# A two-layer diffusion backbone on one core: conditioning pieces loaded without waiting for room, the first norm and the first two tiles by thirds

## What was changed

- Loads: the whole input comes first, then the spatial weights (wsraw), then the eight conditioning pieces in the order 0, 3, 1, 4, 2, 5, 6, 7, each into a buffer of its own, so that none waits for room; then two weight units, and the spatial bias (bsb), which so far came near the start. The pieces of the next conditioning tiles (adv, adu) wait until the eight are used.
- Input: TensorE transposes it into the six banks of the two PSUM sets instead of the two small transpose banks, and the spatial weights after it.
- Squares: ScalarE squares thirds of the tokens (384) between its copies, and GpSimd adds them (it has the function boundary() for this already, used between the later layers), in place of VectorE. TensorE sums each third with one matmul against ones, N=384.
- Conditioning: pieces 0, 1, 2 go through VectorE's products and TensorE's sums. Pieces 3 to 7 are multiplied on TensorE with the conditioning vectors as the weights (two columns wide) and the piece as the moving operand (N=256, eight matmuls a piece); the result is a row for each vector, which ScalarE copies to SBUF and TensorE transposes back in ten small transposes.
- Norm and tiles: the first norm runs by thirds, and third_in_jobs, so far used between layers, computes the first two v jobs side by side, third by third; both conditioning sums of the first turn come behind both jobs.

The diff, without the placing of wsraw in whi's second half and the new semaphores:

```diff
--- before.py
+++ after.py
@@ -49,12 +49,16 @@
 ADA = 6 * DT
 SH1, SC1, G1, SH2, SC2, G2 = (n * DT for n in range(6))
 ADA_HEAD = 2 * DT
+
+HEAD_ORDER = (0, 3, 1, 4, 2, 5, 6, 7)
+HEAD_SUMS = 3
 UNIT = 1024
 
 R_COND, R_BIAS = 0, 2 * DT
 V_N1, V_N2, V_AV, V_QG, V_KVG, V_FG, V_END = 0, 16, 32, 48, 52, 54, 62
 
-T0_PROBS = 4 + 2 * NB + 3 * GT + 6 + 4
+T0_HEAD = 8
+T0_PROBS = T0_HEAD + 3 * GT + 6 + 4
 SWAP = [(p + 16) % 32 for p in range(32)]
...
@@ -180,9 +185,12 @@
         rest = pre_at + 64
         wide = [P, DT, TOK]
 
-        self.xin, self.aldr, self.rowsa, self.rowsb, self.wsraw = region(
-            rest, ("xin", [P, NB, D], F32), ("aldr", [P, 4, 2 * UNIT], F32),
-            ("rowsa", [P, P], F32), ("rowsb", [P, P], F32), ("wsraw", [P, GROUPS, P], F32))
+        self.xin, = region(rest, ("xin", [P, NB, D], F32))
+        head = [P, 2 * UNIT]
+        ald = region(rest + NB * D * 4, *((f"aldr{n}", head, F32) for n in range(6)))
+        self.rowsa, self.rowsb = region(rest + NB * D * 4 + 6 * 2 * UNIT * 4,
+                                        ("rowsa", [P, P], F32), ("rowsb", [P, P], F32))
+        self.wsraw, = region(whi_at + UNIT * 4, ("wsraw", [P, GROUPS, P], F32))
 
         self.hhi, self.hlo, self.ghi, self.glo = region(
             rest, ("hhi", wide, F32R), ("hlo", wide, F32R),
@@ -194,6 +202,11 @@
         self.wst, self.bsb, self.vld, = region(
             late, ("wst", [P, GROUPS, P], F32), ("bsb", [P, GROUPS, P], F32), ("vld", [P, 2, TOK], F32))
         self.adu, = region(late + 2 * UNIT * 4 + 2 * TOK * 4, ("adu", [P, 2, UNIT], F32))
+
+        ald += region(late + 2 * UNIT * 4, ("aldr6", head, F32))
+        ald += region(late + 2 * UNIT * 4 + 2 * TOK * 4, ("aldr7", head, F32))
+        self.aldr = {n: ald[q] for q, n in enumerate(HEAD_ORDER)}
+        self.adr = ald[1]
 
 
         self.early = region(late + 2 * UNIT * 4 + 2 * TOK * 4, ("early0", [P, 2, UNIT], F32R))
@@ -209,7 +222,7 @@
             rest, ("qah", [P, QT, TOK], F32R), ("qal", [P, QT, TOK], F32R), ("cs", [P, 2, TOK], F32))
 
         self.pa, = region(acc_at + TOK * 4, ("pa", [P, 2, 2, 2, P], F32))
-        self.pah, = region(tmp_at + 2 * TOK * 4, ("pah", [P, 4, 2, 2, P], F32))
+        self.pah, = region(tmp_at, ("pah", [P, HEAD_SUMS, 2, 2, P], F32))
         self.csk, = region(acc_at, ("csk", [P, 2, TOK], F32))
 
         self.qnh, self.qnl, self.qrp, self.kth, self.ktl, self.vh, self.vl = region(
...
@@ -401,23 +418,20 @@
         for b in range(NB):
             src = d["x_prompt"][0] if b == 0 else d["x_sample"][0, (b - 1) * P:b * P, :]
             sp.dma_start(k.xin[:, b, :], src).then_inc(k.in_loaded[b], 16)
-            if b == 0:
-                sp.dma_start(k.wsraw[:], d["a_w_s"][0].rearrange("g p q -> p g q")).then_inc(k.ws_loaded, 16)
-                sp.dma_start(k.bsb[:].rearrange("p g q -> p (g q)"),
-                             d["a_b_s"].rearrange("l g q -> l (g q)").partition_broadcast(P)
-                             .rearrange("p a n -> p (a n)")).then_inc(k.ws_loaded, 16)
+        sp.dma_start(k.wsraw[:], d["a_w_s"][0].rearrange("g p q -> p g q")).then_inc(k.ws_loaded, 16)
 
         first = d["ada_w"][0].rearrange("(k p) n -> p k n", p=P)
-        for n in range(ADA_HEAD // 2):
-            if n >= 4 and n % 2 == 0:
-                sp.wait_ge(k.al_used, (n - 2) // 2)
-            elif n >= 4:
-                sp.wait_ge(k.al_summed, (n - 3) // 2)
-            sp.dma_start(k.aldr[:, n % 4, :].rearrange("p (k c) -> p k c", k=DT),
-                         first[:, :, n * 256:n * 256 + 256]).then_inc(k.al_loaded[n % 4], 16)
+        for n in HEAD_ORDER:
+            sp.dma_start(k.aldr[n][:].rearrange("p (k c) -> p k c", k=DT),
+                         first[:, :, n * 256:n * 256 + 256]).then_inc(k.al_loaded[n], 16)
         w_in = d["a_w_in"][0]
         self.in_unit(w_in, AW)
         self.in_unit(w_in, AW + P)
+        sp.dma_start(k.bsb[:].rearrange("p g q -> p (g q)"),
+                     d["a_b_s"].rearrange("l g q -> l (g q)").partition_broadcast(P)
+                     .rearrange("p a n -> p (a n)")).then_inc(k.bs_loaded, 16)
+        sp.wait_ge(k.al_used, ADA_HEAD // 2)
+        sp.wait_ge(k.al_summed, HEAD_SUMS)
 
         slots = [[w[:, u, :] for u in range(2)] for w in (k.adv, k.adu)]
         for h in range(2):
@@ -430,7 +444,7 @@
             self.in_unit(w_in, h * P)
         sp.wait_ge(k.ad_summed, self.V.n)
         self.ada_job(2, 0)
-        sp.wait_ge(k.sq_used, DT + GT)
+        sp.wait_ge(k.sq_used, GT)
         with repeat(sp, GT // 2 - 1, (self.U, 4), (self.V, 4)) as i:
             self.mixer_turn(i, False)
         self.mixer_turn(GT // 2 - 1, True)
@@ -646,7 +660,7 @@
                 self.mean_square(0)
         self.U.step(2)
 
-    def third_in_jobs(self):
+    def third_in_jobs(self, early=True):
 
         k, nc, J = self.k, self.nc, self.J
         self.unit_ready()
@@ -661,17 +675,21 @@
                         self.eng.wait_ge(k.lo3_ready, 24 * self.N + 8 * t + m + 1)
                     elif t == 0 and m == 0:
                         self.unit_ready(1)
-                        self.eng.wait_ge(k.freed[J.odd(1)], J.half(1))
+                        if early:
+                            self.eng.wait_ge(k.freed[J.odd(1)], J.half(1))
                         ps.append(k.sets[J.odd(1)])
-                    wh, wl = (k.early[u][:, p, m * P:(m + 1) * P] for p in range(2))
+                    if early:
+                        wh, wl = (k.early[u][:, p, m * P:(m + 1) * P] for p in range(2))
+                    else:
+                        wh, wl = self.weight(self.U.odd(u), m * P)
                     for p, (w, x) in enumerate(((wh, k.hhi), (wh, k.hlo), (wl, k.hhi))):
                         last = nc.tensor.matmul(ps[u][:, t, 0:CH], w, x[:, m, third(t)],
                                                 start=(m == 0 and p == 0), stop=(m == DT - 1 and p == 2))
                     if t == 2 and m == DT - 1:
                         self.close(last)
-                if t == 0 and n == 3:
+                if early and t == 0 and n == 3:
                     self.mean_square(1)
-            if t == 0:
+            if early and t == 0:
                 self.mean_square(2)
         self.U.step(2)
         self.N += 1
@@ -740,36 +758,36 @@
         pe.wait_ge(k.rows_loaded, 16 * 9)
         self.turn([k.rowsa[0:2 * DT + 2 * ADA, :]])
         self.turn([k.rowsb[0:V_END, :]])
-        pe.wait_ge(k.ws_loaded, 32)
-        for n in range(2):
-            self.turn([k.wsraw[:, 4 * n + g, :] for g in range(4)])
         for b in range(NB):
             pe.wait_ge(k.in_loaded[b], 16)
             for n in range(2):
-                self.turn([k.xin[:, b, (4 * n + f) * P:(4 * n + f + 1) * P] for f in range(4)])
+                g = 2 * b + n
+                if g >= 6:
+                    pe.wait_ge(k.x_free[n], g // 2 - 2)
+                out = k.sets[g // 3 % 2][:, g % 3, :]
+                for f in range(4):
+                    last = nc.tensor.transpose(out[:, f * P:(f + 1) * P],
+                                               k.xin[:, b, (4 * n + f) * P:(4 * n + f + 1) * P], k.ident[:])
+                last.then_inc(k.x_turned, 1)
+        pe.wait_ge(k.ws_loaded, 16)
+        for n in range(2):
+            self.turn([k.wsraw[:, 4 * n + g, :] for g in range(4)])
         pe.wait_ge(k.ones_set, 1)
-        self.Q.step(DT)
-        self.statistics()
-        pe.wait_ge(k.freed[0], 1)
-        pe.wait_ge(k.t_free[0], 1)
-        ps = k.sets[0]
-        for n in range(0, ADA_HEAD // 2, 2):
-            pe.wait_ge(k.al_loaded[n % 4], 16 * (n // 4 + 1))
-            for u in range(2):
-                for i in range(DT):
-                    c = 4 * n + 2 * u
-                    last = nc.tensor.matmul(ps[:, 0, c:c + 2],
-                                            k.aldr[:, n % 4, i * 256 + u * P:i * 256 + (u + 1) * P],
-                                            k.cond[:, i, :], start=(i == 0), stop=(i == DT - 1))
-            last.then_inc(k.al_used, 1)
-        for n in range(1, ADA_HEAD // 2, 2):
-            pe.wait_ge(k.al_summed, n // 2 + 1)
-            for u in range(2):
-                for c in range(2):
-                    o = 4 * n + 2 * u + c
-                    last = nc.tensor.matmul(ps[:, 0, o:o + 1], k.pah[:, n // 2, u, c, :], k.ones[:, 0:1],
-                                            start=True, stop=True)
-            last.then_inc(k.al_used, 1)
+        for n in range(2):
+            pe.wait_ge(k.x_free[n], NB)
+        self.head_rows(3)
+        self.mean_square(0)
+        self.head_rows(4)
+        self.head_sums(0)
+        self.mean_square(1)
+        self.head_rows(5)
+        self.head_sums(1)
+        self.mean_square(2)
+        self.head_rows(6)
+        self.head_rows(7)
+        self.head_sums(2)
+        pe.wait_ge(k.al_rows, 3)
+        self.turn([k.adr[0:2, j * P:(j + 1) * P] for j in range(ADA_HEAD - 2 * HEAD_SUMS)], 2)
```

(184 more changed lines are left out.)

## The computation

```python
def _rms_norm(x, g):
    return x * lax.rsqrt(jnp.mean(x * x, axis=-1, keepdims=True) + EPS) * g

def _modulate(h, shift, scale):
    return h * (1 + scale) + shift

def _chunk_mlp(h, w_in, v_g, w_s, b_s, w_out):      # w_in: 1024 x 4096
    z = gelu(h @ w_in)
    u, v = jnp.split(z, 2, axis=-1)
    v = _rms_norm(v, v_g).reshape(B, L // CHUNK, CHUNK, A_GROUPS, A_GROUP_DIM)
    s = jnp.einsum('gpq,bnqgc->bnpgc', w_s, v) + b_s.T[:, :, None]
    return (u * s.reshape(B, L, A_WIDTH)) @ w_out

# layer i; cond is c_ctx for the context tokens and c for the latent ones
mod = silu(cond) @ ada_w[i] + ada_b[i]               # ada_w[i]: 1024 x 6144
sh1, sc1, g1, sh2, sc2, g2 = jnp.split(mod, 6, axis=-1)
h = _modulate(_rms_norm(x, norm1_g[i]), sh1, sc1)
x = x + g1 * _chunk_mlp(h, ...)
x = x + g2 * _swiglu(_modulate(_rms_norm(x, norm2_g[i]), sh2, sc2), ...)
```

## The kernel as it stood

| | before |
|---|---|
| median time of the program (3 runs) | 3549.28 us (3548.8 to 3552.91) |
| the profiled execution's own time | 3565.53 us |
| its span | 3564.0 us |
| TensorE busy over the span | 3288.0 us (92%) |
| VectorE busy | 1801.0 us (51%) |
| ScalarE busy | 946.7 us (27%) |
| GpSimd busy | 132.5 us (4%) |
| mean granted TensorE clock | 0.954 |
| in 0 to 120 us of the span: TensorE, VectorE, ScalarE busy | 74.5, 77.7, 46.3 us |
| granted clock in the six stretches of 20 us | 1.00, 0.80, 0.59, 0.50, 0.66, 0.85 |

### Profiler output for the unedited kernel

One profiled execution on the slowest core, in us unless ns is written; L12 is line 12 of the kernel. 1 busy time (PEld: TensorE's weight loads), 2 busy tenths in 40 slices (PEclk: granted clock), 3 DMA queues, 4 the chain that ended last, 5 costly groups with the idle time before them and its releaser, 6 DMA issues.

```text
span 3564.0 us, 48476 instructions
## 1 busy us (share of the span) xinstructions
PE 3288.0 (92%) x18923; PEld 3188.3 (89%) x18923; DVE 1801.0 (51%) x3017; ACT 946.7 (27%) x1244; POOL 132.5 (4%) x172
## 2 busy tenths in 40 slices
PE   6899999997999999999779889899888999999997
PEld 5899999997999999999779778788778999999996
DVE  5766787877433333333744555565554333333333
ACT  2322211213211111111422454454543111111114
POOL 0000000002100000000400000000000000000002
PEclk6999999998999999999989989999998999999999
DMA  6343433331111111111113200000100111111111
GB/s 202 99 145 121 134 103 102 113 104 30 36 42 41 41 47 41 41 41 39 42 32 108 74 20 26 20 27 25 32 12 24 42 41 41 41 41 47 41 41 59
DMA packets 272665, 210.25 MB, mean 59 GB/s; under 512 B 15102, under 2 KB 243756, under 8 KB 272572
## 3 DMA queue, kind: packets, MB, share of 16 engines
q1 hardware_dynamic: 260908, 163.50, 15.1%
q0 software_dynamic: 11664, 45.39, 3.6%
HBM read 185.10 MB, written 23.76 MB: 59 GB/s over the span
## 4 chain that ended last, share of the span: by engine, by line
PE 82%; DVE 9%; ACT 5%; issue 3%; DMA 1%; POOL 0%; SPq 0%; ACTq 0%; DVEq 0%; POOLq 0%
PE set L531 67%; PE set L947 4%; PE set L935 3%; PE turned L710 2%; ACT tmp L1010 2%; DVE soft L2199 1%; PE set L608 1%; ACT pr L1010 1%; PE set L920 1%; DVE ptl L2215 1%; PE set L908 1%; PE set L565 1%; DVE x L1665 1%; DVE tmp L1688 1%; PE set L761 1%
## 5 line engine op out<-in xcount | busy, mean ns | idle before, releaser
L531 PE MATMUL set<-hhi,whi 128*128 128x384 f32 x2904 | 671.6, 339 | 21.7 <-DVE hlo L1652 10.7
L531 PE MATMUL set<-hlo,whi 128*128 128x384 f32 x2904 | 665.5, 337 | 0.0
L531 PE MATMUL set<-hhi,wlo 128*128 128x384 f32 x2904 | 664.3, 336 | 0.0
L1869 DVE SCALAR_TENSOR_TENSOR x<-set,mod,x 128x128 f32<-128x128 f32 x744 | 413.4, 611 | 302.5 <-PE set L531 302.5
L531 PEld LDWEIGHTS set<-hhi,whi 128*128 128x128 f32 x2904 | 522.5, 191 | 26.1 <-issue 13.9
L531 PEld LDWEIGHTS set<-hlo,whi 128*128 128x128 f32 x2904 | 523.7, 190 | 0.0
L531 PEld LDWEIGHTS set<-hhi,wlo 128*128 128x128 f32 x2904 | 522.6, 189 | 0.0
L1582 DVE TENSOR_TENSOR wlo<-wraw,whi 128x1024 fp32r<-128x1024 f32 x207 | 252.3, 1221 | 472.0 <-ACT whi L1010 442.3
L1010 ACT ACTIVATE whi<-wraw 128x1024 fp32r<-128x1024 f32 x207 | 217.5, 1052 | 729.9 <-PE set L531 702.9
L1010 ACT ACTIVATE tmp<-set 128x1152 f32<-128x1152 f32 x97 | 110.0, 1134 | 844.6 <-PE set L531 833.5
L531 PE MATMUL set<-ghi,whi 128*128 128x384 f32 x1296 | 294.9, 335 | 6.2 <-ACT tmp L1010 6.2
(11 more groups left out here) (222 smaller groups left out, 4117.7 us busy)
## 6 DMA issues: line engine op xcount, KB each, us to landing
wraw<-in_f_w_in SPq DMA_DIRECT2D x176, 256.0 KB, 3.0
adu<-in_ada_w SPq DMA_DIRECT2D x48, 512.0 KB, 6.0
wraw<-in_f_w_out SPq DMA_DIRECT2D x88, 256.0 KB, 2.8
wraw<-in_a_w_in SPq DMA_DIRECT2D x64, 256.0 KB, 4.5
v_scratch<-vst POOLq DMA_DIRECT2D x16, 576.0 KB, 3.0
vld<-v_scratch POOLq DMA_DIRECT2D x16, 576.0 KB, 4.4
q_scratch<-tmp POOLq DMA_DIRECT2D x16, 576.0 KB, 3.4
aldr<-in_ada_w SPq DMA_DIRECT2D x8, 1024.0 KB, 8.1
```

The costliest lines, as they stand in the source:

```text
L531: last = nc.tensor.matmul(ps[:, b, 0:cols], w, m[:, b * cols:(b + 1) * cols], start=(i == 0 and p == 0), stop=(i == n - 1 and p == 2))
L1869: last = v.scalar_tensor_tensor(dst, src, k.mod[:, gate + n, c:c + 1], dst, ALU.mult, ALU.add)
```

## On the chip

New time over old: 0.9956, so close to no change.

| | before | after |
|---|---|---|
| median time (20 runs each) | 3561.05 us (3544.54 to 3568.38) | 3544.22 us (3537.55 to 3548.54) |
| ratio to before, 95% interval | | 0.9956 (0.9947 to 0.9965) |
| span of the profiled execution | 3564.0 us | 3543.6 us |
| gain of the first norm exists, us in the span | 83.47 | 59.49 |
| third v job starts | 136.03 | 117.60 |

Over 20 runs the kernel before takes 3561 us; the 3549.28 us that the forecast started from was the median of three, at the low end of that spread. The change makes the program 16.8 us faster by the medians. The stages agree: 24.0 us sooner at the gain, 18.4 at the third job, 16.0 behind the v jobs. From there to the end the two traces take 3205.8 and 3201.4 us; over the eight kernels profiled here this remainder lies between 3199.2 and 3205.8, so it bears no effect of the change that can be told from that spread.

The account below looks back on a forecast made before the run. The prediction took TensorE at the start to be short of inputs, with the first norm waiting for its gain; gain 30 us earlier, distance to the third job kept, rest unchanged: 3549 minus 29 gives 3520 us, range 3510 to 3534.

Parts of the forecast that it names:

- The base: Whole program before the change: taken as 3549 us, from which 29 us were subtracted.
- The gain of the first norm: At the start, before the first norm: the gain exists at 53 us instead of 83.47, 30 us earlier.
- VectorE's price for three conditioning pieces: Conditioning at the start: VectorE needs 6.2 us per piece, about 39 us in all if the first lands at 21.
- The other path to the gain: TensorE's rows from near 25 to near 47 us, then about 6 us of further work, gain at 53 us.
- The five rows of TensorE: Conditioning on TensorE: five rows start near 25 us and end near 47, partly at the full clock.
- what follows them: Behind TensorE's rows: sums, row copy, transposes and gain add about 6 us.
- The distance from gain to third v job: First norm and first two v jobs: kept at about 52 us, earlier job ends offset by uncovered conditioning sums.
- the rest is the same: Program behind the third v job: claimed to be the same as before the change.
- The strongest rival that the forecast named: Rows at half clock put gain at 68 us; with uncovered VectorE work, 3549 to 3552 us; no separate chance given.
- Its other half: Second part of the strongest rival: uncovered VectorE work behind the norm costs 16 us or more; no separate chance given.

## Looking back

### Why the prediction was wrong in size, and right in direction

The forecast was 3520 us, 29 faster, with a range of 3510 to 3534; measured were 3544.22 us against 3561.05, 16.8 faster. That the first norm waited for the conditioning pieces, and that the change would feed it sooner, was right; which engine would then set the pace was not. Four numbers were off.

**The base.** 3549 us was the median of three runs of the kernel before. Twenty runs gave 3561.05, with 3544.54 to 3568.38 as their extremes. Some 12 of the 24 us between forecast and time lie here, and have nothing to do with the change. The forecast had no term for this spread. Nor does its sum quite add up: a gain at 53 us instead of 83.47 and the distance kept give 30 to 31 us, where 29 were taken off.

**The gain of the first norm, forecast at 53 us of the span, came at 59.49 (before: 83.47).** The step that failed was VectorE's price for three conditioning pieces, 6.2 us each, 39 us in the span for the last. The last was done at 52.2 us. The change puts GpSimd's 21 additions of squares right beside them, from 15.7 to 39.4 us. The forecast took VectorE's price from a trace in which GpSimd was idle. The first piece landed at 23.8 us instead of 21, and beside the additions it took 16.2 us: its products came one to an addition, 1.09 us each instead of 0.40. With the additions cut to 8 columns the fourteen products took 5.70 us instead of 15.25 and the gain came at 52.89 us, with TensorE's rows then as the limit. The Trainium skill, page "SBUF — State Buffer", section "SBUF: two separate sides", says that VectorE and GpSimd share a port pair that is an exclusive lock for a whole instruction and not a division of bandwidth, and that a VectorE instruction with two inputs in SBUF takes part in it against a GpSimd one that reads SBUF. By that rule the trace agrees for VectorE: 1.09 us a product against 1.13 from addition to addition. GpSimd was not held back: its additions came 1.14 us apart before VectorE's products began and 1.14 beside them. The same section says that transfers and engines can't slow each other; here too the measurement agrees, since 386 GB/s were arriving beside the 5.70 us.

The other path to the gain was sized well and placed wrongly. The five rows of TensorE (pieces 3 to 7, the piece as the moving operand) were forecast from 25 to 47 us, partly at the full clock; they took 21.6 us of TensorE's time, but the last ended at 57.5 us, as three of them stand behind the sums of VectorE's late first piece. The 52.89 us without the slow piece are the forecast's 53 by some luck: the rows ended there at 50.95 us, 4 later than forecast, and what follows them took 2 us instead of 6.

Three reciprocals of 384 columns, 2.54 us each, were not priced at all. Before, VectorE took reciprocals of 9 columns, 0.22 us. Two of them stand ahead of the gain; they lay on the chain only because VectorE was late, as the 52.89 us without the slow piece show. The third delays the second third of the norm, and no run took it away.

**The distance from gain to third v job, kept at 52 us, was 58.1.** The forecast let two things cancel: both jobs end sooner when they run side by side, and VectorE's two conditioning sums then stand behind them uncovered. The first was worth 12.5 us (last matmul of the two jobs 37.1 us behind the gain instead of 49.6), the second cost 18.0 (from there to the third job 21.0 us instead of 3.0). With both jobs side by side, VectorE's second sum has no TensorE work beside it any more. With that sum cut to an eighth of its work, the third job started at 111.88 us instead of 117.60. With this and the short additions together it started at 106.16 us and the program took 3531.34 us, 12.9 less than the changed kernel: at the third job the two terms account for 11.4 of the 12.6 us that were missing there. (The forecast's terms put it at 105 us.) Over whole tiles again, as in the kernel before but with the rest of the change, the third job started at 115.72 us and the ratio to before was 0.9955, the same as the change's 0.9956. So the part of the change that computes the norm and the first two jobs by thirds brought nothing. In the norm by thirds GpSimd slows VectorE once more: from 73.5 to 77.2 us GpSimd multiplies 128x384 tiles for the norm, and four VectorE instructions of that shape took 4.4 us there, where later ones took 0.62 each; no run took this away by itself.

**Behind the third job** "the rest is the same" held to 2.4 us: 18.4 us of lead there are 16.0 behind the sixteenth v job. The traces point to the granted clock. In the eight kernels profiled, the stretch from the third job to the sum behind the sixteenth takes 222.2 to 222.4 us in three, all with a mean granted clock of 0.99, and 224.3 to 224.7 us in five, all with 0.98; the kernel before is among the three, the changed one among the five. From 140 to 160 us (us, PE, PEld, DVE, ACT and POOL busy, PEclk, DMA share, GB/s), the kernel before and the changed one:

```profile
140.00:160.00 20.00, 19.16 (x117) 18.84 (x116) 14.68 (x35) 3.24 (x3) 0.53 (x1) 1.00 0.35 110
140.00:160.00 20.00, 19.18 (x106) 18.63 (x105) 13.41 (x30) 3.24 (x3) 0.53 (x1) 0.91 0.34 110
```

What made the clock fall there stays open.

**Main cause of what the change does bring.** The rows: with pieces 3 to 7 multiplied as before (the piece as weights, two moving columns) and the rest of the change in place, the gain came at 69.22 us instead of 59.49, the sum behind the v jobs at 352.00 instead of 342.21, and the program took 3556.55 us instead of 3544.22, so that only 0.9982 (0.9970 to 0.9993) of the time of before remained, against 0.9956 (0.9947 to 0.9965). That is 9.8 of the 16.0 us of lead behind the v jobs. A row piece takes TensorE 3.54 us at the full clock; the form with two moving columns took 6.62 us, at a granted clock of 0.50 (the 1.2 GHz level) from 40 to 60 us although the engine was busy in all of that stretch. What the rows save is the clock: at 0.50 the matmuls of a row piece start 0.43 us apart (26.9 to 29.9 us), so a row piece of 16 records would take 6.8 us there, an estimate, no less than the other form. The strongest rival that the forecast named, rows at the half clock throughout with the gain at 68 us, is out: the granted clock was 1.00 from 50 to 60 us, and the last two rows took 7.07 us together. Its other half, 16 us or more of uncovered VectorE work, came true in itself (18.0 us).

Room for all pieces is the second part: with the waits of four buffers put back the gain came 4.5 us later; in time this is 4.3 us by the ratios (0.9968, 0.9952 to 0.9983, whose interval overlaps that of the change). If the parts simply add up, which was not tried, 9.8 of the 24.0 us at the gain remain. They would be the input and its squares no longer standing ahead of the products (TensorE's products start at 26.6 us instead of 52.4); no run undid that part alone.

### What to carry to other kernels

When a change gives an idle engine work, price its neighbour's instructions again for that stretch: adding on GpSimd is not free for a VectorE that reads two SBUF operands beside it, and here the additions that ran beside fourteen products cost VectorE 10 us and the start 6.6. Running two jobs side by side takes away the cover of whatever stood behind the first, so look for what the second job hid before counting its earlier end. Turning a product round so that the wide operand moves was worth 9.7 us at this start, by way of the granted clock. And a forecast smaller than a per cent needs to know the spread of the kernel before, not the median of three runs.

### What was not expected of the hardware

- VectorE's 128x256 product and sum took 1.09 us beside GpSimd's 128x384 additions and 0.40 us without them, one product for each addition; the same additions cut to 8 columns left 5.70 us for fourteen.
- With products of two moving columns and their sums TensorE was busy in 20.00 of 20 us and was granted 0.50 of its clock; with rows of 256 moving columns and two weight columns the granted clock was 1.00 in the stretch of 50 to 60 us.
- The profile shows a granted clock of 1.00 from the very start of the span, and the durations at the start say otherwise. In the changed kernel the first sixteen weight loads of the input's transposes come 0.21 us apart, and eight of the same shape from 14.6 us on 0.11 us apart (start us, busy us):

```profile
8.16 3.28 PEld L769 LDWEIGHTS set<-ident,xin 128*128 128x128 f32 x16 [1.39 <-DMA xin<-in_x_prompt]
14.60 0.86 PEld L769 LDWEIGHTS set<-ident,xin 128*128 128x128 f32 x8 [0.26 <-DMA xin<-in_x_sample]
```

  The step lies at 13.2 us (one load took 0.23 us until then and 0.14 after), so the clock began at its half level. In the kernel before the same step lies at 18.5 us, so the 1.00 shown there for 0 to 20 us is not what was granted in all of it. The Trainium skill, page "TensorE: Matmul & The Clock Gate", section "Part 1: The HAM clock gate", says that activity releases a clock that is throttled by default. The start of the trace agrees: half clock at first, full clock at 13.2 us, behind the first transposes.
- A reciprocal of 128x384 took VectorE 2.54 us, over four times its product and sum of the same shape (0.62 us).
